# A hybrid recurrent decoder layer on one core: the first four feed-forward blocks row by row over four PSUM banks

### What does this kernel compute?

```python
mix = jnp.einsum('btd,de->bte', merged, p['w_out'])
x = x + _rmsnorm(mix, p['norm_post_mix'])
hf = _rmsnorm(x, p['norm_pre_ffn'])
gu = jnp.einsum('btd,df->btf', hf, p['w_ff_in'])
g, u = jnp.split(gu, 2, axis=-1)
ff = jnp.einsum('btf,fd->btd', jax.nn.silu(g) * u, p['w_ff_out'])
x = x + _rmsnorm(ff, p['norm_post_ffn'])
```

### What does the change do?

The first four blocks of the feed-forward (two pairs) are computed together: for every row, 12 matmuls go into the four banks G[0] to G[3]. For this the first eight weight pieces are cut otherwise: pieces 0 to 5 hold two rows of four blocks, pieces 6 and 7 four rows of two blocks. Blocks 4 and 5 (the third pair) go to the banks M[1] and M[2], blocks 6 and 7 to G[2] and G[3], and the loop begins at turn 2. The scaled rows and the sums with the residual are kept in three PSUM slots (M[1] to M[3]), the norm's factor in M[0]; ScalarE copies a finished row back to xres, squares four rows at a time, and splits a weight piece after every second row. The sum of squares is a chain of 15 additions in place of one reduction; the first half of the output product is copied into mix in place of being added to zeros.

```diff
--- before.py
+++ after.py
@@ -1302,8 +1302,13 @@
         use_pass = [len(range(b, NF, 4)) for b in range(4)]
         use_out = [u + KD // 2 for u in use_pass]
-        use_ff = [[u + KD // 4 + 15 * h for u in use_out] for h in range(2)]
-        use_ffo = [[u + 11 for u in use_ff[h]] for h in range(2)]
+        TURNS = HALF // 2
+        use_ff = [[use_out[b] + KD // 4 + h * (TURNS + 4 - (b < 2)) for b in range(4)] for h in range(2)]
+        use_ffo = [[use_ff[h][b] + TURNS - (h == 0 and b < 2) for b in range(4)] for h in range(2)]
+
+        def lag(h, b):
+
+            return int(h == 0 and b < 2)
         LEAD = 16
@@ -1316,6 +1321,18 @@
                     eng.wait_ge(S(f"evac{b}"), use_pass[b] + n // 2 + 2)
         END_MORE = 8
+
+        def first_ff(p):
+
+            if p < 6:
+                return a["w_fi"][0:4, :, p * 256:p * 256 + 256].rearrange("b p n -> p b n"), 4
+            return a["w_fi"][2 * p - 12:2 * p - 10, :, 1536:2048].rearrange("b p n -> p b n"), 2
+
+        def first_tiles(p):
+
+            if p < 6:
+                return [(k, b, 2 * b + k - 2 * p) for k in (2 * p, 2 * p + 1) for b in range(4)]
+            return [(12 + k, b, 4 * (b % 2) + k) for b in (2 * p - 12, 2 * p - 11) for k in range(4)]
 
         def phases():
@@ -1354,7 +1371,7 @@
                 nc.tensor.nop().then_inc(S(f"evac{b}"), 1)
                 nc.tensor.nop().then_inc(S(f"evac_m{b}"), 1)
-            def products(p, q, b, tiles, hi, lo, k0, first, last, halves_made=None):
+            def products(p, q, b, tiles, hi, lo, k0, first, last, halves_made=None, banks=G):
                 pe.wait_ge(S("w_lo_made"), p + (RING + 1))
                 for k in range(tiles):
@@ -1362,7 +1379,7 @@
                         pe.wait_ge(S(halves_made), k0 + k + 1)
                     wh = w_hi[:, q % RING, k * P:(k + 1) * P]
                     wl = w_lo[:, q % RING, k * P:(k + 1) * P]
-                    out = G[b][:, 0:T]
+                    out = banks[b][:, 0:T]
                     pe.matmul(out, wh, hi[:, k0 + k, :], start=first and k == 0, stop=False)
                     pe.matmul(out, wh, lo[:, k0 + k, :], start=False, stop=False)
                     mm = pe.matmul(out, wl, hi[:, k0 + k, :], start=False, stop=last and k == tiles - 1)
@@ -1445,17 +1462,35 @@
             for h in range(2):
                 base = FF0 + h * (FFIN + FFOUT)
                 if h == 0:
-
                     for b in range(4):
-                        p, made = base + 2 * b, ("x2_lo_made" if b == 0 else None,)
-                        block_of(use_ff[h][b], b, [(p, 2 * b, 8, x_hi, x_lo, 0) + made,
-                                                   (p + 1, 2 * b + 1, 8, x_hi, x_lo, 8) + made])
-                        if b == 1:
-                            sum_squares("x2")
-                with pe.Fori(1 - h, HALF // 2) as i:
+                        pe.wait_ge(S(f"evac{b}"), use_ff[0][b] + 1)
+                    for p in range(8):
+                        pe.wait_ge(S("w_lo_made"), FF0 + p + (RING + 1))
+                        tiles = first_tiles(p)
+                        for k in sorted({tile[0] for tile in tiles}):
+                            row = [(G[b][:, 0:T], slice(t * P, t * P + P)) for kt, b, t in tiles if kt == k]
+                            pe.wait_ge(S("x2_hi_made"), k + 1)
+                            for out, cols in row:
+                                pe.matmul(out, w_hi[:, p % RING, cols], x_hi[:, k, :], start=k == 0, stop=False)
+                                pe.matmul(out, w_lo[:, p % RING, cols], x_hi[:, k, :], start=False, stop=False)
+                            pe.wait_ge(S("x2_lo_made"), k + 1)
+                            for out, cols in row:
+                                mm = pe.matmul(out, w_hi[:, p % RING, cols], x_lo[:, k, :], start=False, stop=k == KD - 1)
+                        mm.then_inc(S("w_used"), 1)
+                    pe.wait_ge(S("x2_kept"), KD)
+                    for b in (1, 2):
+                        for half in range(2):
+                            p = FF0 + 6 + 2 * b + half
+                            products(p, p % RING, b, 8, x_hi, x_lo, 8 * half, half == 0, half == 1, banks=M)
+                            if p == FF0 + 8:
+                                sum_squares("x2")
+                    for b in (2, 3):
+                        p = FF0 + 8 + 2 * b
+                        block_of(use_ff[0][b] + 1, b, [(p, p % RING, 8, x_hi, x_lo, 0), (p + 1, (p + 1) % RING, 8, x_hi, x_lo, 8)])
+                with pe.Fori(2 - 2 * h, TURNS) as i:
                     for b in range(4):
                         p = i * 8 + (base + 2 * b)
-                        block_of(i + use_ff[h][b], b, [(p, 2 * b, 8, x_hi, x_lo, 0), (p + 1, 2 * b + 1, 8, x_hi, x_lo, 8)])
+                        block_of(i + (use_ff[h][b] - lag(h, b)), b, [(p, 2 * b, 8, x_hi, x_lo, 0), (p + 1, 2 * b + 1, 8, x_hi, x_lo, 8)])
                 base += FFIN
                 with pe.Fori(0, 4) as i:
                     for b in range(4):
@@ -1525,8 +1560,13 @@
             with sp.Fori(1, KD // 4) as i:
                 for q in range(8):
                     out_weights(i * 8 + (OUT0 + q), q, bass.ds(i * 4 + q % 4, 1))
+            for p in range(8):
+                src, n = first_ff(p)
+                sp.wait_ge(S("w_lo_made"), FF0 + p + 1)
+                sp.dma_start(w_raw[:, p % RING, :].rearrange("p (b n) -> p b n", b=n), src
+                             ).then_inc(S(f"w_raw_in{p % RING}"), 16)
             for h in range(2):
-                with sp.Fori(0, HALF // 2) as i:
+                with sp.Fori(1 - h, TURNS) as i:
                     for q in range(8):
                         load(i * 8 + (FF0 + h * (FFIN + FFOUT) + q), q,
                              one(a["w_fi"][bass.ds(i * 4 + (h * HALF * 2 + q // 2), 1), :, (q % 2) * 1024:(q % 2) * 1024 + 1024]))
@@ -1539,9 +1579,9 @@
         @block.scalar
         def _(act):
-            split_early = (AHEAD, AHEAD + 1, AHEAD + 2, FF0 + AHEAD)
-
-            def run(base, turns, pat, tasks):
+            split_early = (AHEAD, AHEAD + 1, AHEAD + 2)
+
+            def run(base, turns, pat, tasks, done=0):
                 n = len(pat)
@@ -1567,7 +1607,7 @@
                     nc.scalar.activation(w_hi[:, slot, 0:tiles * P], w_raw[:, slot, 0:tiles * P],
                                          ACT.Copy).then_inc(S("w_hi_made"), 1)
-                peeled = base in (0, FF0)
+                peeled = base == 0
                 if peeled:
                     for q in range(n):
@@ -1575,7 +1615,7 @@
                         if q in tasks:
                             tasks[q](0)
                 if turns > 1 + peeled:
-                    with act.Fori(int(peeled), turns - 1) as i:
+                    with act.Fori(max(done, int(peeled)), turns - 1) as i:
                         turn(i, False)
                 turn(turns - 1, True)
@@ -1665,20 +1705,28 @@
             high_merged(KD - 1)
             run(OUT0, KD // 4, [8] * 8, {})
+            def ff_split(n):
+                p = FF0 + n
+                act.wait_ge(S(f"w_raw_in{p % RING}"), 16 * (p // RING + 1))
+                act.wait_ge(S("w_used"), p + 1)
+                nc.scalar.activation(w_hi[:, p % RING, :], w_raw[:, p % RING, :], ACT.Copy).then_inc(S("w_hi_made"), 1)
+
+            ff_split(3)
             root("mix")
             for k in range(KD):
+                slot = M[1 + k % 3][:, 0:T]
                 act.wait_ge(S("x2_made"), k + 1)
-                nc.scalar.activation(x_hi[:, k, :], xres[:, k, :], ACT.Copy, scale=V("g_pre2", k)).then_inc(S("x2_hi_made"), 1)
-            nc.scalar.activation(mix[:, :, :], xres[:, :, :], ACT.Square).then_inc(S("x2_sq"), 1)
-            early = FF0 + AHEAD
-            act.wait_ge(S(f"w_raw_in{early % RING}"), 16 * (early // RING + 1))
-            act.wait_ge(S("w_used"), early + 1)
-            nc.scalar.activation(w_hi[:, early % RING, :], w_raw[:, early % RING, :], ACT.Copy).then_inc(S("w_hi_made"), 1)
-            root("x2")
+                nc.scalar.activation(x_hi[:, k, :], slot, ACT.Copy, scale=V("g_pre2", k)).then_inc(S("x2_hi_made"), 1)
+                nc.scalar.activation(xres[:, k, :], slot, ACT.Copy).then_inc(S("x2_kept"), 1)
+                if k % 4 == 3:
+                    act.wait_ge(S("x2_kept"), k + 1)
+                    nc.scalar.activation(mix[:, k - 3:k + 1, :], xres[:, k - 3:k + 1, :], ACT.Square).then_inc(S("x2_sq"), 1)
+                if k >= 5 and k % 2:
+                    ff_split(4 + (k - 5) // 2)
             for h in range(2):
                 def silu(j):
                     def task(i):
-                        act.wait_ge(S(f"evac{2 * j}"), i + (use_ff[h][2 * j] + 2))
+                        act.wait_ge(S(f"evac{2 * j}"), i + (use_ff[h][2 * j] - lag(h, 2 * j) + 2))
                         nc.scalar.activation(gate[:, j, :], gate[:, j, :], ACT.Silu).then_inc(S("silu_made"), 1)
```

(104 more changed lines are left out.)

### Where does the old version spend its time?

How to read it: one execution, slowest core, us unless ns; L and a number is a source line. 1 busy time by engine, 2 the same in 40 slices (tenths; PEclk the granted TensorE clock), 3 DMA queues, 4 the chain that set the end, 5 groups by cost and what they waited for, 6 DMA issues and landing times.

```text
span 2214.4 us, 39904 instructions
## 1 busy us (share of the span) xinstructions
PE 2136.8 (96%) x15845; PEld 2078.3 (94%) x15845; DVE 734.3 (33%) x1129; ACT 747.2 (34%) x879; POOL 1433.8 (65%) x1100
## 2 busy tenths in 40 slices
PE   6999999999999999999999699999999999999995
PEld 6988999989999998999999599999999999999995
DVE  4556444386423223416633711111000111111223
ACT  4353333334322221343333333333333333333331
POOL 5764845566844443778877177777777777777773
PEclk9999999999999998999999699999999999999997
DMA  6644644444633332468654144444555545444552
GB/s 213 200 163 151 197 146 156 154 148 135 186 114 120 112 120 79 136 188 283 223 198 145 46 152 149 146 150 147 149 152 148 155 148 148 150 148 148 148 149 84
DMA packets 116325, 336.74 MB, mean 152 GB/s; under 512 B 14197, under 2 KB 43229, under 8 KB 115586
## 3 DMA queue, kind: packets, MB, share of 16 engines
q1 hardware_dynamic: 99282, 313.18, 45.6%
q10 hardware_dynamic: 16944, 22.15, 2.7%
HBM read 311.41 MB, written 23.88 MB: 151 GB/s over the span
## 4 chain that ended last, share of the span: by engine, by line
PE 41%; POOL 29%; issue 28%; DVE 1%; POOLq 0%; ACT 0%; DVEq 0%
POOL w_lo L1346 29%; PE bank L1366 14%; PE bank L1367 14%; PE bank L1368 14%; DVE mix L1853 0%; DVE xres L1856 0%; POOLq L1340 0%; POOLq L1344 0%; DVE rstd L1723 0%; PE bank L1379 0%; POOLq L1346 0%; ACT rstd L1585 0%; DVE ssum L1790 0%; DVE term L1787 0%; DVE mix L1842 0%
## 5 line engine op out<-in xcount | busy, mean ns | idle before, releaser
L1346 POOL TENSOR_TENSOR w_lo<-w_raw,w_hi 128x512 fp32r<-128x512 f32 (+1 forms) x1096 | 1433.6, 1334 | 746.6 <-ACT w_hi L1642 367.0
L1366 PE MATMUL bank<-x_hi,w_hi 128*128 128x320 f32 x3360 | 1064.8, 317 | 44.1 <-POOL w_lo L1346 35.8
L1368 PE MATMUL bank<-x_hi,w_lo 128*128 128x320 f32 x3360 | 1049.1, 312 | 0.0
L1367 PE MATMUL bank<-x_lo,w_hi 128*128 128x320 f32 x3360 | 1049.0, 312 | 0.0
L1366 PEld LDWEIGHTS bank<-x_hi,w_hi 128*128 128x128 f32 x3360 | 640.8, 191 | 61.2 <-issue 41.1
L1367 PEld LDWEIGHTS bank<-x_lo,w_hi 128*128 128x128 f32 x3360 | 641.6, 191 | 1.4
L1368 PEld LDWEIGHTS bank<-x_hi,w_lo 128*128 128x128 f32 x3360 | 640.9, 191 | 0.0
L1567 ACT ACTIVATE w_hi<-w_raw 128x1024 fp32r<-128x1024 f32 (+1 forms) x329 | 340.2, 1036 | 419.1 <-PE bank L1368 394.3
L1642 ACT ACTIVATE w_hi<-w_raw 128x1024 fp32r<-128x1024 f32 x180 | 188.7, 1057 | 463.0 <-PE bank L1368 412.8
L1366 PE MATMUL bank<-a_hi,w_hi 128*128 128x320 f32 x704 | 217.4, 309 | 0.0
L1368 PE MATMUL bank<-a_hi,w_lo 128*128 128x320 f32 x704 | 217.4, 309 | 0.0
(11 more groups left out here) (324 smaller groups left out, 1394.3 us busy)
## 6 DMA issues: line engine op xcount, KB each, us to landing
w_raw<-in_w_f SPq DMA_DIRECT2D x212, 512.0 KB, 4.0
w_raw<-in_w_fi SPq DMA_DIRECT2D x176, 512.0 KB, 3.8
w_raw<-in_w_fo SPq DMA_DIRECT2D x64, 512.0 KB, 3.5
front_scratch<-ev ACTq DMA_DIRECT2D x106, 160.0 KB, 2.4
w_raw<-in_w_br SPq DMA_DIRECT2D x32, 512.0 KB, 4.8
w_raw<-in_w_o SPq DMA_DIRECT2D x32, 512.0 KB, 3.8
arena<-front_scratch SPq DMA_DIRECT2D x24, 640.0 KB, 5.8
w_raw<-in_w_fo SPq DMA_DIRECT2D x32, 384.0 KB, 3.2
```

The costliest lines, as they stand in the source:

```text
L1346: low = nc.gpsimd.tensor_tensor(w_lo[:, q % RING, c0:c1], w_raw[:, q % RING, c0:c1], w_hi[:, q % RING, c0:c1].bitcast(F32), ALU.subtract)
L1366: pe.matmul(out, wh, hi[:, k0 + k, :], start=first and k == 0, stop=False)
L1367: pe.matmul(out, wh, lo[:, k0 + k, :], start=False, stop=False)
L1368: mm = pe.matmul(out, wl, hi[:, k0 + k, :], start=False, stop=last and k == tiles - 1)
```

### What were the times without the change?

| what | value |
|---|---|
| time, median of 3 | 2212.67 us (2212.23 to 2213.68) |
| the profiled execution: its time, its span | 2216.17 us, 2214.4 us |
| TensorE matmul busy | 2136.8 us, 96% |
| GpSimd busy | 1433.8 us, 65% |
| ScalarE busy | 747.2 us, 34% |
| VectorE busy | 734.3 us, 33% |
| mean granted TensorE clock | 0.974 of full speed |

### What did the forecast say?

TensorE was taken to bound the kernel, except at the junction before the feed-forward. Six blocks done at 1278 instead of 1302 us give 24 us off 2212.7, less 1.5 us for waits: 2190 us, range 2183 to 2199.

### Did it help?

New time over old: 0.9875, so faster.

| | us |
|---|---|
| before, median of 4 | 2213.18 (2212.23 to 2214.76) |
| after, median of 4 | 2187.30 (2186.07 to 2187.84) |
| ratio | 0.9875, 95% interval 0.9864 to 0.9887 |
| the profiled executions, time (span) | 2216.17 (2214.4) and 2186.07 (2184.3) |

A forecast was written before the change was run, and what follows sets the result against it.

The forecast's parts named there:

- 24 us less: From the output projection to six feed-forward blocks done: about 1302 us before, 1278 after, 24 us off 2212.7.
- 1.5 us for waits: In the row loop: 1.5 us taken off the gain for VectorE and ScalarE waiting over three PSUM slots.
- half clock some 4 us: At the first rows reaching TensorE: dense work, 12 matmuls a row, leaves half clock for only some 4 us.
- split the weight pieces 4 and 5: Kernel before, behind the rows: ScalarE, in root and first silu, splits these pieces only at 1264.0 and 1272.9 us.
- Dropping the memset is off the path: At the junction: removing the 4.3 us memset was claimed to lie off the path.
- ScalarE set the pace at 1.8 us a row: Changed row loop: high half 0.56, copy about 0.47, quarter square, half of a 1.04 split; 1.8 us in all.
- the last low half at 1258: End of the changed row loop: sixteen rows were to end near 1258 us.
- the sum at 1266.5: Norm behind the rows: fifteen chained additions, about 0.55 us each, end at 1266.5 us, hardly later than piece 8.
- six blocks done at 1278: Changed feed-forward: after piece 8 at 1266 us, three pieces more end the six blocks at 1278.
- half piece: TensorE behind the changed rows: rows end near 1258 us, the half piece left behind them at 1262.5.
- The estimate of before, 1302: Kernel before: from piece 5 ready at 1276.5, 24.2 us plus about 2 us half clock; six blocks done about 1302.
- rival of slow handshakes over the slots: Row loop: handshakes take 3.3 us a row instead of 1.8, adding 24 us or more, about 2218 us; slower 0.03.

### Why was the prediction right, and where its terms were off?

The forecast was 2190 us, 2183 to 2199: 24 us less between the output projection and the end of the sixth feed-forward block, less 1.5 us for waits. Measured were 2187.3 us, 25.9 below before. The way was right, more work on each row and weight splits that no longer come late; the engine that sets the pace of the rows was named wrongly, and the end of the six blocks was put 5 us too late.

Differences "by the trace" are those of the stretch from the root behind the output projection to the last norm's reciprocal, 968.5 us before and 939.8 after.

**The main cause.** Between the output projection and the feed-forward, VectorE and ScalarE bring forth the 16 rows of the activation, one every 1.33 us in the kernel before, and TensorE had only one block, three matmuls, to do with each. It did 13 matmuls in 5 us, where it does some 35 when nothing holds it. With four blocks on each row it has 12, which takes it 1.76 us, and it did 36 in the same 5 us. With the four blocks put back one after the other, and the rest of the change kept as far as the order of the weights allows, the kernel took 2201.3 us, 14.0 more than the changed kernel (15.7 by the trace). 28.1 us after the root (the square root of the norm behind the output projection, where the stretch begins) it had done 48 matmuls where the changed kernel had done 148. That is a little more than half of the gain. Some 2.5 us of the 15.7 only make up for what the new rows cost: with a slot and a copy a row took 1.43 us in that kernel, not 1.33.

**It is the undone work, not the clock alone.** While it followed the rows in the kernel before, TensorE's granted clock was 0.50, the lower of its two levels, 1.2 of 2.4 GHz; in the changed kernel it rose to full at 1232.3 us, 3.7 us after the first matmul. Yet with surplus matmuls that brought the clock to full by 1236 us, and no wanted work brought forward, the kernel with its blocks one after the other took 2201.2 us, the same as without them (1.1 us less by the trace). Dense rows do need full clock: the first row's 12 matmuls, at half clock, took 3.3 us in the changed kernel, the later ones 1.76. The forecast had given half clock some 4 us, which fits.

**The rest of the gain lies behind the rows.** In the kernel before, the five blocks behind block 0 took 52 us, from 1250.8 to 1302.8, where five times 7.04 are 35. TensorE waited 9.8 us of that, and the rest, 7 us, is mostly half clock. The prediction said that ScalarE, held by the root and the silu, split the weight pieces 4 and 5 (a piece is half a block's weights) too late, at 1264.0 and 1272.9. That was so: TensorE waited 4.2 and 2.3 us for them, 1.5 us for piece 3 before, and 1.9 us for the norm's sum of squares. In the changed kernel it had none of these waits, and was at full clock.

Moving the splits alone gave only 2210.1 us, 3.4 below 2213.5 (5.3 by the trace). TensorE then waited 1.5 us for weights but 4.4 us for the sum of squares. The sum was 2.1 us later after the root, because GpSimd, fed by the early split, made its half in the midst of the rows and stretched two of VectorE's steps, with both inputs in SBUF, from about 0.5 to 1.55 us. Behind the sum stood a memset of 4.33 us. "Dropping the memset is off the path" holds for the changed kernel only: in the kernel before and in the one with early splits alone it stood ahead of the first evacuation, at 1272.0 and 1276.3 us, and so ahead of the silu and of the splits behind it. What it cost by itself no run shows.

Putting the third pair of blocks back into the banks that wait for the norm cost 7.4 us (2194.7), since in that kernel TensorE was through with the rows at 1259 us and the norm's factor was only there at 1264. The prices of the single parts overlap and are not to be added up.

**Terms that were mis-sized.** A low half is what VectorE makes of a row for the third of its fp32r matmuls, the high half what ScalarE makes. The prediction had ScalarE set the pace at 1.8 us a row, the last low half at 1258, the sum at 1266.5 and six blocks done at 1278. In the trace ScalarE's high half and copy together take 0.85 us, start to start, because each overlaps the one before (0.51 to 0.53 and 0.43), where the sum had counted 1.03. The last low half ended at 1252.4, 1.54 us a row from the first at 1229.4, so TensorE's own 1.76 us a row was the pace, and it ended the four blocks at 1258.6. The prediction put 4.5 us for a "half piece" behind its rows; by its own count of matmuls these are a whole piece and six matmuls, 4.4 us, so the time was right and the word wrong. The additions ended at 1261.0, ahead of TensorE, which came to the norm's matmul at 1262.1. The six blocks were done at about 1273 (from 1258.6 on four pieces of 3.52 us and 0.3 us for the norm's matmul). That is 5 us earlier than forecast; 1.1 of it is an earlier start of the rows. The estimate of before, 1302, was good: VectorE evacuated the sixth block at 1303.0. The 1.5 us set aside for waits over the slots were not needed: TensorE saw none. All these errors point the same way, to a larger gain than forecast; by the traces it was 28.7 us against 22.5.

**Why the slots are in PSUM.** A row's sum stands in one of three scratch rows, the slots, in PSUM banks. The prediction named no reason for that place, and its rival of slow handshakes over the slots (3.3 us a row, 2218 us) did not occur. A milder form of it did with the slots in SBUF: rows of about 2.1 us, past TensorE's 1.76. With nothing else changed, the kernel took 2195.8 us, 8.5 more: VectorE's operations with two tensors in SBUF stretched from 0.48 to about 1.6 us while GpSimd made weight halves, and the one with a PSUM input stayed at 0.55. TensorE waited 3.0 us for low halves, and half clock followed. The Trainium skill, "SBUF — State Buffer", section "SBUF: two separate sides", says that a VectorE operation with two SBUF inputs and a GpSimd operation that reads SBUF exclude each other for a whole instruction; the 1.61 and 1.58 us here, against GpSimd halves of 1.3 us, agree, and so does GpSimd's piece, which grew from 2.55 to 2.79 us.

**What remains.** The touched stretch is 28.7 us shorter in the two traces, the medians differ by 25.9. The code ahead of it is nearly the same, and its end scattered over 3.7 us in seven profiles. The traced execution of before was 3.0 us slower than its median, that of after 1.2 faster; whether the 2.8 us between the two figures are scatter alone is not settled.

### What carries over to other kernels?

Where a producer hands out rows more slowly than the matrix engine eats them, look at how much wanted work each row releases: more output blocks per row, in as many banks as are free, fill the time, and surplus work that only keeps the clock up does not. Then see what a moved step collides with in its new place: early weight splits cut the waits for weights from 7.9 to 1.5 us, but set GpSimd to work beside VectorE's rows, and the wait for the norm grew from 1.9 to 4.4 us. Beside a busy GpSimd, give VectorE operations one operand in PSUM.

### What was not expected of the hardware?

- With the blocks put back one after the other TensorE followed the rows from 1229 us on and was at half clock until 1254; in the changed kernel its clock was full 3.7 us after the first matmul. Holding it at full through 18 of those microseconds, by surplus matmuls, was worth 1.1 us by the trace, as at half clock the three matmuls (0.27 us apart) still fit into a row's 1.43 us.
- In one chain of additions in the changed kernel, the first, of two rows of squares in SBUF, took 0.95 us beside GpSimd (0.50 in the kernel with the slots in SBUF, where GpSimd was idle then), the thirteen that follow, with the accumulator in PSUM, 0.50 us each; later its products of two tensors in SBUF took up to 1.58 us.
- ScalarE's two steps of a row, reading PSUM, took 0.85 us start to start where their durations add up to 0.96.
